# Hybrid encoder step on 8 cores: keys and values stored by chunk with eight more weight places, and row products in two passes by bank

## What was changed

Three things are changed.

1. `Kc` and `Vc` are laid out with the chunk outermost, so that the keys and the values of one group of two chunks each fill one stretch of 4 KB per partition. When a group of the recurrence is finished, these two stretches serve as places for weight pieces: eight more places over the four groups. `frelu`, which lay where the values are, moves to the recurrence's scratch. A piece now goes to the place that comes free first by the order of use (`place_loads`), where it went round a ring.
2. A row product can be done in two passes over its last `by` pieces, bank 0 in the first and bank 1 in the second. WB does so for its last 4 pieces (3 before), WO and the last feed-forward block for all 8 (3 before), F0 for all 8 (not at all before). The semaphore that frees a piece is signalled in the second pass.
3. The row sums of the norms, and the ScalarE operations on them, go by bank. The turn of bank 1, three or two late modulation pieces, the turn of the tails and the sum of bank 0 are placed between or inside the passes. The eight late modulation pieces stood behind WO; two of them now stand ahead of it, three behind it and three inside F0.

```diff
-BY_BANKS = 3
+WB_BY_BANKS = 4
-    Kc, Vc = sb("Kc", [P, HP, NCH, 2, CH], at=r_k), sb("Vc", [P, HP, NCH, 2, CH], at=r_v)
+    Kc, Vc = sb("Kc", [P, NCH, HP, 2, CH], at=r_k), sb("Vc", [P, NCH, HP, 2, CH], at=r_v)
-    frelu = [sb(f"frelu{i}", [P, SLOTS, QT], at=r_v + i * D * 4) for i in range(2)]
+    frelu = [sb(f"frelu{i}", [P, SLOTS, QT], at=r_ds + 8192 + i * D * 4) for i in range(2)]
-    raw_at += [sb(f"raw_x{i}", [P, D], at=r_k + i * D * 4)[:, :] for i in range(4)]
+    raw_at += [sb(f"raw_{'kv'[kv]}{g}", [P, D], at=(r_k, r_v)[kv] + g * D * 4)[:, :] for kv in range(2) for g in range(len(GROUPS))]
-    LATE_ADA = {B_WO: 2 * ADA_BURST}
+    LATE_ADA = {B_WB: 2, B_WO: 6}
...
+    def place_loads():
+
+        at = use_times()
+        free = {p: (2 * EARLY + p, ("ada0", p)) for p in range(RAW)}
+        free.update({p: (AFTER_V + p / 1000, ("kv_done", 0)) for p in range(RAW, RAW + MORE_RAW)})
+        for g in range(len(GROUPS)):
+            for n, p in enumerate((K_SLOT + g, V_SLOT + g)):
+                free[p] = (STEPS * (g + 1) - 0.5 + n / 10, ("group", g))
+        place, frees = {}, {}
+        for i in load_order:
+            if i in over_x:
+                place[i], frees[i] = K_SLOT + over_x.index(i), ("x", 0)
+                continue
+            p = min(free, key=lambda p: free[p][0])
+            place[i], frees[i] = p, free[p][1]
+            free[p] = (at[i], ("piece", i))
+        return place, frees
...
+            elif kind == "group":
+
+                sp.wait_ge(S["s_done"], GROUPS[by][0] + 3)
...
-        def last_steps(out, b, lhs):
-
-            for n, of_bank in enumerate(BANKS):
-                for k in range(KT - BY_BANKS, KT):
-                    last = rows_step(out, b, k, lhs[:, of_block(k), :], False, k == KT - 1, of_bank)
-                if n == 0:
+        def all_steps(out, b, lhs, by, start, stop, wait=None, beside=None):
+
+            beside = beside or {}
+            passes = [(None, range(SLOTS), range(KT - by))] + [(n, of_bank, range(KT - by, KT)) for n, of_bank in enumerate(BANKS)]
+            for n, of, ks in passes:
+                for k in ks:
+                    if (n, k) in beside:
+                        beside[n, k]()
+                    last = rows_step(out, b, k, lhs[:, of_block(k), :], start and k == 0, stop and k == KT - 1, of, wait if k == 0 else None)
+                if n == 0 and by and b in (B_WB, B_WO, B_F23):
                     last.then_inc(S["bank_done"], 1)
...
-        def sum_quarters(n):
-
-            pe.wait_ge(S["squares_done"], n + 1)
+        def sum_quarters(n, bank):
+
+            pe.wait_ge(S["squares_done"], 2 * n + bank + 1)
+            at, size = 12 + SLOTS * n + BANKS[bank][0], len(BANKS[bank])
             for q in range(4):
-                last = T_.matmul(B3[SR * q:SR * q + SR, QT:QT + SLOTS], like[:, :], stat[:, 12 + SLOTS * n:12 + SLOTS * n + SLOTS],
-                                 start=True, stop=True)
+                last = T_.matmul(row_sums(n, bank)[SR * q:SR * q + SR, :], like[:, :], stat[:, at:at + size], start=True, stop=True)
...
-        product("WB", B_WB, ogT, by_banks=True)
-        turn_banks("TYM", ym, "ym_done", "ym_turned")
-        product("WO", B_WO, ymT, wait="ym_ready", by_banks=True)
+        product("WB", B_WB, ogT, by=WB_BY_BANKS)
+        turn_bank("TYM", 0, ym, "ym_done", "ym_turned")
         pe.wait_ge(S["o_kept"], NQ)
-        late_ada(B_WO)
-        pe.wait_ge(S["s_done"], NCH + 1)
-        pe.wait_ge(S["tails_a"], 1)
-        T_.transpose(B2[0:NT_Q + NT_A, 0:P], tails[:, :], ident[:, :]).then_inc(S["tail_t"], 1)
-        sum_quarters(0)
-        turn_banks("THN", hn2, "hn2_done", "h2_turned")
-        product("F0", B_FF1[0], hT, wait="h2_ready")
+        late_ada(0, 2)
+        product("WO", B_WO, ymT, by=KT, wait="ym_ready", start_unit=False,
+                beside={(0, 3): lambda: turn_bank("TYM", 1, ym, "ym_done", "ym_turned")})
+        sum_quarters(0, 0)
+        late_ada(2, 3)
+        sum_quarters(0, 1)
+        turn_bank("THN", 0, hn2, "hn2_done", "h2_turned")
+        product("F0", B_FF1[0], hT, by=KT, wait="h2_ready",
+                beside={(0, 1): lambda: late_ada(5, 3), (0, 3): lambda: turn_bank("THN", 1, hn2, "hn2_done", "h2_turned"),
+                        (0, 5): turn_tails})
...
-        ff2(3, by_banks=True)
-        sum_quarters(1)
+        ff2(3, by=KT, beside={(1, 6): lambda: sum_quarters(1, 0)})
+        sum_quarters(1, 1)
...
-            for s in range(SLOTS):
-                if s in (BANKS[0][0], BANKS[1][0]):
-                    act.wait_ge(S["x_done"], 2 * n + (1 if s in BANKS[0] else 2))
-                at = 12 + SLOTS * n + s
-                ch.note(AC(squared[:, s, :], x_own[:, s, :], ACT.Square, accum_out=stat[:, at:at + 1]))
-            ch.wait()
-            AC(stat[:, 11:12], stat[:, 10:11], ACT.Copy).then_inc(S["squares_done"], 1)
...
+            for bank, of_bank in enumerate(BANKS):
+                act.wait_ge(S["x_done"], 2 * n + bank + 1)
+                for t in of_bank:
+                    at = 12 + SLOTS * n + t
+                    ch.note(AC(squared[:, t, :], x_own[:, t, :], ACT.Square, accum_out=stat[:, at:at + 1]))
+                ch.wait()
+                AC(stat[:, 11:12], stat[:, 10:11], ACT.Copy).then_inc(S["squares_done"], 1)
...
```

More of the change, by code:

```diff
@@ L248, in build @@
     x_full = [nc.alloc_semaphore(f"x_full{i}") for i in range(4)]
-    raw_full = [nc.alloc_semaphore(f"raw_full{i}") for i in range(RAW + MORE_RAW)] + x_full
+    raw_full = [nc.alloc_semaphore(f"raw_full{i}") for i in range(RAW + MORE_RAW)]
     ada0_full = [nc.alloc_semaphore(f"ada0_full{i}") for i in range(2 * KT)]
+    raw_full += x_full + ada0_full[0:len(GROUPS)]
     A = t_in
@@ L317, in part @@
         return SPLIT.index(i)
[L322 to L346, removed]
     part_place = [f % PARTS for f in range(N_SPLIT)]
-    raw_fills = {i: 16 * [raw_place[j] for j in load_order[:n + 1]].count(raw_place[i]) + (16 if i in extra_of else 0)
-                 for n, i in enumerate(load_order)}
     def lo_made(eng, f):
@@ L407, in ada_pieces, with use_times @@
         return [stream.index((ADA, 2 * KT + j)) for j in range(first, first + ADA_BURST)]
+    half_units = 2 * len(KV_UNITS)
+    load_order = [0]
+    for n in range(half_units):
+        load_order += [3 * (n + 1)] * (n + 1 < half_units) + [3 * n + 1, 3 * n + 2]
+    load_order += range(len(load_order), N_PIECES)
+    assert sorted(load_order) == list(range(N_PIECES)) and ADA_BURST == 4
+    over_x = (1, 2, 4, 5)
+    K_SLOT, V_SLOT = RAW + MORE_RAW, RAW + MORE_RAW + len(GROUPS)
+    EARLY, AFTER_V, TAIL = -10000, -1, 1000
+    def use_times():
+        at = {i: EARLY + n for n, i in enumerate(load_order)}
+        for step, u, k in mix:
+            for i in ([pos(MIX_BLOCK[u], k)] if u in MIX_BLOCK else ada_pieces(u) if u[0] == "A" else []):
+                at[i] = step
+        for i in range(pos(B_WA, 0), N_PIECES):
+            at[i] = TAIL + i
+        return at
+    def place_loads():
[14 more added lines that the diff above has]
+        return place, frees
+    raw_place, raw_freed_by = place_loads()
+    raw_fills = {}
+    for n, i in enumerate(load_order):
+        before = 1 if raw_place[i] >= K_SLOT else 0
+        raw_fills[i] = 16 * (before + [raw_place[j] for j in load_order[:n + 1]].count(raw_place[i]))
     def first_of_quarter(r):
@@ L474, in tokens, with row_sums @@
         return slice(s * SSTEP + fresh(s).start, s * SSTEP + SR)
+    def row_sums(n, bank):
+        at, where = (QT, B3) if bank == 0 else (0, (B0, B2)[n])
+        return where[:, at:at + len(BANKS[bank])]
     def slots(n):
@@ L504, in load @@
             i = load_order[n]
-            if i in extra_of:
+            kind, by = raw_freed_by[i]
+            if kind == "x":
                 sp.wait_ge(S["xt_ready"], KT)
-            elif in_ring.index(i) < RAW:
-                sp.wait_ge(S["ada_used"], raw_place[i] + 1)
-            elif raw_before[i] is None:
+            elif kind == "ada0":
+                sp.wait_ge(S["ada_used"], by + 1)
+            elif kind == "kv_done":
                 block_ready(sp, B_V)
                 sp.wait_ge(S["h_split"], KT)
-            elif raw_before[i] in SPLIT:
-                lo_made(sp, part(raw_before[i]))
-            else:
-                used(sp, raw_before[i])
-            if RAW + EXTRA <= n and i < pos(B_WA, 0):
+            elif kind == "group":
+                sp.wait_ge(S["s_done"], GROUPS[by][0] + 3)
+            elif by in SPLIT:
+                lo_made(sp, part(by))
+            else:
+                used(sp, by)
+            if RAW + len(over_x) <= n and i < pos(B_WA, 0):
                 back = load_order[n - AHEAD]
@@ L880, in group_scores @@
                 for p, hp, h, b, o in heads:
-                    k = Kc[:, hp, c0 + e, p, :]
+                    k = Kc[:, c0 + e, hp, p, :]
                     if c0 + e >= NCH - NQ:
@@ L935, in token_products @@
```

(68 more changed lines are left out.)

## What the kernel has to compute

```
h  = RMSNorm(x) * (1 + scale1(c)) + shift1(c)
P  = h @ w_in                       # split into pb, pc, ph, q, k, v, z, a, b, ga, gb
yA = W_aout( pb * dwconv3(pc * ph) )
yB = W_bout( GatedRMSNorm( GatedDeltaRule(conv4(q, k, v)), z ) )   # 8 heads, chunks of 64
x  = x + gate1(c) * W_o( sigmoid(ga) * yA + sigmoid(gb) * yB )
h  = RMSNorm(x) * (1 + scale2(c)) + shift2(c)
x  = x + gate2(c) * W2( relu(h W1)^2 )                             # d_ff = 4096
y  = RMSNorm(x) * (1 + scale_f(c)) + shift_f(c)
```

## Where the time went without the edit

| | us |
|---|---|
| median of 2 runs | 538.84 (537.28 to 540.4) |
| the profiled execution's own time | 533.87 |
| its span, slowest core (core 5) | 532.1 |
| spans of the other cores | 517.3 to 525.2 |
| TensorE busy, core 5 | 464.7 (87%) |
| VectorE busy | 202.6 (38%) |
| ScalarE busy | 129.6 (24%) |
| DMA, bytes moved | 126.08 MB, mean 237 GB/s |
| granted TensorE clock, mean of each core | 0.943 (core 5) to 0.965 |
| the same, core 5 from 420 to 440 us | 0.91 |
| DMA of core 5, 360 to 400 us | 167, then 129 GB/s |
| DMA of core 5, 420 to 500 us, in stretches of 20 us | 326, 346, 337, 335 GB/s, share 0.99 to 1.01 |

### One profiled run, no edit

The page is one execution under the profiler, slowest core; times in us unless marked ns, Lnnn a source line. Parts: engine busy times, 40 slices in busy tenths (PEclk is TensorE's granted clock), DMA queues, the critical chain, the costliest instruction groups (busy, mean ns, idle before and its releaser), DMA issues.

```text
span 532.1 us, 16363 instructions; the slowest of 8 cores (517.3 to 532.1 us)
## 1 busy us (share of the span) xinstructions
PE 464.7 (87%) x7447; PEld 306.5 (58%) x7447; DVE 202.6 (38%) x333; ACT 129.6 (24%) x257; POOL 67.9 (13%) x152
## 2 busy tenths in 40 slices
PE   0767999999996977997898899999799989999893
PEld 0414777777774645564565566666565656565451
DVE  0006847566607444574367035612631210000003
ACT  6735437633411212012300003030320211100001
POOL 7420000510002210042002310231000000000000
PEclk9955999999999897899799899999999989999997
DMA  8999736787867998568655865557159999999971
GB/s 229 324 324 329 214 129 230 238 225 246 264 232 251 289 314 241 160 145 199 235 155 154 275 196 160 200 166 226 42 178 271 295 309 365 334 331 330 348 293 33
DMA packets 43927, 126.08 MB, mean 237 GB/s; under 512 B 4697, under 2 KB 15682, under 8 KB 43858
## 3 DMA queue, kind: packets, MB, share of 16 engines
q1 hardware_dynamic: 40382, 120.28, 70.3%
q0 software_dynamic: 1632, 3.64, 3.2%
q10 hardware_dynamic: 1844, 1.11, 0.7%
HBM read 124.09 MB, written 0.92 MB: 235 GB/s over the span
## 4 chain that ended last, share of the span: by engine, by line
PE 76%; DMA 8%; DVE 6%; issue 4%; SPq 4%; ACT 1%; DVEq 0%
PE gp L989 27%; PE gp L700 15%; PE dp L989 6%; PE dp L913 5%; DMA raw<-in_w_ff 4%; DMA ada_w<-in_ada_w 4%; PE dp L718 4%; SPq L501 3%; PE dp L922 3%; PE dp L924 2%; PE dp L959 2%; PE dp L947 1%; PE dp L972 1%; PE gp L784 1%; PE dp L936 1%
## 5 line engine op out<-in xcount | busy, mean ns | idle before, releaser
L989 PE MATMUL gp<-raw,own_h 128*32 128x256 f32 x1344 | 90.1, 398 | 6.9 <-issue 6.9
L989 PEld LDWEIGHTS gp<-raw,own_h 128*32 128x32 f32 x1344 | 39.8, 113 | 34.4 <-issue 13.5
L700 PE MATMUL gp<-hn_hi,w_hi 128*128 128x512 f32 x112 | 45.8, 409 | 0.0
L1598 DVE TENSOR_TENSOR mm<-mm,dp 128x256 f32<-128x256 f32 x36 | 13.7, 418 | 83.0 <-PE dp L924 83.0
L989 PE MATMUL dp<-raw,f 128*32 128x256 f32 x768 | 43.3, 380 | 2.2 <-DMA raw<-in_w_ff 2.2
L989 PE MATMUL gp<-raw,hT 128*32 128x256 f32 x768 | 44.1, 389 | 0.6 <-ACT hT L1375 0.6
L700 PE MATMUL gp<-hn_lo,w_hi 128*128 128x512 f32 x112 | 44.3, 396 | 0.0
L700 PE MATMUL gp<-hn_hi,w_lo 128*128 128x512 f32 x112 | 44.3, 395 | 0.0
L1487 DVE SCALAR_TENSOR_TENSOR acc<-xp,vecs,acc 128x512 f32<-128x512 f32 x48 | 38.8, 808 | 1.7
L989 PEld LDWEIGHTS gp<-raw,hT 128*32 128x32 f32 x768 | 25.6, 113 | 17.9 <-issue 2.3
L645 POOL TENSOR_TENSOR nb<-at,lvl 128x512 f32<-128x512 f32 x20 | 26.9, 1353 | 69.9 <-DVE at L1583 46.0
(11 more groups left out here) (291 smaller groups left out, 633.6 us busy)
## 6 DMA issues: line engine op xcount, KB each, us to landing
raw<-in_w_in SPq DMA_DIRECT2D x72, 512.0 KB, 5.9
raw<-in_w_ff SPq DMA_DIRECT2D x64, 512.0 KB, 18.9
raw<-in_ada_w SPq DMA_DIRECT2D x28, 512.0 KB, 4.8
ada_w<-in_ada_w SPq DMA_DIRECT2D x16, 512.0 KB, 20.9
raw<-in_final_ada_w SPq DMA_DIRECT2D x16, 512.0 KB, 8.5
raw<-in_w_a_out SPq DMA_DIRECT2D x8, 512.0 KB, 4.2
raw<-in_w_b_out SPq DMA_DIRECT2D x8, 512.0 KB, 4.3
raw<-in_w_o SPq DMA_DIRECT2D x8, 512.0 KB, 5.3
```

The lines of the kernel that those rows point to most:

```text
L700: last = T_.matmul(out, lhs, rhs, start=start and n == 0, stop=stop and n == len(pairs) - 1)
L989: last = T_.matmul(out[SR * q:SR * q + SR, s, :], lhs[:, s * SSTEP:s * SSTEP + SR], w[:, q * QT:(q + 1) * QT], start=start and s % 2 == 0, ...
L1598: last = TT(m, m, cols(dp[:, 2 + t, 0:n * HP * CH], l, t), ALU.add)
```

## Expected

Behind the recurrence TensorE was taken to set the pace, with loads hidden except for 2.2 us of w_ff waits. Savings of 2.2 + 1.2 + 1.0 + 0.8 + 2.6 = 7.8 us gave 531 us, range 525.5 to 537.

## On the chip

Slower: a run takes 1.2% more time than it did.

The changed kernel takes 1.0125 times as long as the kernel before, with a 95% interval of 1.010 to 1.0151: slower by 1.25%. The forecast was 531 us, 1.4% less.

The account below looks back on a forecast made before the run.

Parts of the forecast that it names:

- the waits for the feed-forward weights w_ff: Last two second feed-forward blocks: earlier loads were to end TensorE's waits for w_ff, saving 2.2 us and not 12.
- the DMA share between 360 and 400 us: Before the second feed-forward blocks: DMA engines moved only 129 to 167 GB/s, so the stream could end about 12 us earlier.
- its way to the slower side: Loads filling the recurrence make another core late, or w_ff waits return: about 544 us; slower by over 2% 0.08.
- The joints between the products with w_b, w_o and F0: Passes by bank and late pieces: 1.2 us saved before w_o, 1.0 before F0, and 0.8 in F0.
- The 0.8 us for a higher clock in F0: F0 took 12.1 us at mean granted clock 0.91; shorter idle times before it were to give 0.8 us back.
- shorten the end by 2.6 us: Last product to last hn: 6.0 us, with about 3.4 left once bank 0 is summed beneath the second pass.
- A product in two passes needs its last piece early: Two-pass blocks: no place freed until the second pass, last piece needed after two thirds; w_ff waits might return, about 544 us.
- the 7.8 forecast: Whole kernel: total saving of 7.8 us, or 1.4%, from 2.2 + 1.2 + 1.0 + 0.8 + 2.6.

## Review

### Why the prediction was wrong

The main cause: the change adds eight places (buffers for one load of weights, 512 KB) that come free during the chunk recurrence. The loads into them delay TensorE's own supply of instructions there. The recurrence (from the first score product to the spread of the modulation rows behind w_a_out) grew from 226.9 to 235.2 us (mean of the 8 cores), with 4.7 us more of idle time in which TensorE waited for no other engine and no load that the profile names (the profile calls it issue), and 3.8 us more of busy time for the same work, at a granted clock that falls after the stalls. The end of the kernel, behind the first feed-forward block F0, gained 4.8 us, too little to pay for it, and the kernel became 1.25% slower.

What shows it (each recurrence is the mean of the 8 cores of one profiled execution, each ratio is against the kernel before):

- With everything of the change kept but the eight places never used, the recurrence took 226.9 us again.
- With spare loads into these places, which nothing reads, it took 233.9 us. So traffic alone brings back 7.0 of the 8.3 us, without any change of layout, order of use or passes by bank.
- With at most 2 loads outstanding everywhere up to w_o's, it took 220.9 us, and the time came to 0.992 (0.982 to 1.002). With that bound only behind the stage of keys and values, the changed kernel took 0.984 (0.972 to 0.996) of the kernel before, and with the same bound the two recurrences, with the change and without it, differ by 0.3 us.

That the stalls are late blocks of instructions is shown by their timing. From 160 us on, the changed kernel has 72 waits of more than 0.6 us without a releaser, on its 8 cores together. Each ended 1.2 to 1.6 us after a packet of 16 KB of the instruction queue (q8) had landed, and each stands a whole number of steps of about 127 matmuls, or 254 instructions with their weight loads, from the others; the 49 of the kernel before do the same, within 1.0 to 1.7 us. In the stall of 3.1 us on core 0, the packet started 10.6 us after the one before it, where 4 to 6 us is the rule in the kernel before at this place, and it took only 0.93 us itself. So the packet is late and not slow. No row tells when it was asked for; that it stands behind the weight loads is concluded from the runs above.

The Trainium skill, "Runtime: NRT & Kernel Launch", section "Instruction fetch mechanics", says that each sequencer refills its instruction memory in blocks of 16 KiB (256 instructions) over a DMA queue of its own while it runs the current one; the packet size and the distance between the stalls agree. It also calls the cost "mostly hidden". Here it is not: issue took 11.5 us of the recurrence before and 16.2 after, and the measurement decides.

The recurrence is where this hurts. In its dense stretches 127 matmuls take 4.3 to 5 us (core 0 of the kernel before), so a block of instructions is soon used up. Behind it they take about 7 us, and the stalls are rare there although the DMA engines are full.

A second sign is the time that other loads take beside the weights. Between 215 and 245 us on core 3, behind the first group of chunks, the load of the gate rows (eg) needed 12.6 us to land in the changed kernel and 3.8 us with the eight places unused, and TensorE's stall was 5.3 us against 1.2. The instruction queue moved 3 packets in this stretch in the changed kernel and 5 with the eight places unused. The rows of the DMA views (queue: packets, MB, share; then engine, op, count, KB, us to landing), first the changed kernel:

```profile
q8 instruction: 3, 0.05, 0.7%
...
raw_v<-in_final_ada_w SPq DMA_DIRECT2D x1, 512.0 KB, 10.2
eg<-gate_e POOLq DMA_DIRECT2D x1, 512.0 KB, 12.6
```
```profile
q8 instruction: 5, 0.08, 1.0%
...
eg<-gate_e POOLq DMA_DIRECT2D x1, 512.0 KB, 3.8
```

Step by step:

1. Eight more places were to move about 12 us of loads forward and end the waits for the feed-forward weights w_ff, worth 2.2 us. Right: counted from the end of the recurrence, the last piece of w_ff landed after 107.1 us in place of 120.5. The worth was larger than forecast: with the layout and the places alone the end went from 89.3 to 86.2 us, 3.1 us, with no wait for w_ff left in any core.
2. The loads that move forward were taken to cost nothing where they go. This was assumed without being said, and it is the step that failed. The forecast looked at the DMA share between 360 and 400 us and called it free. Most of the loads that moved went to the places freed behind the groups, next to the densest stream of instructions. The warning was in the profile: idle time put down to issue, 6.9 us before the row products of the mix on the slowest core, is on TensorE and in the stage that gets more traffic. The forecast named it in its way to the slower side, gave 0.08 to a loss of more than 2% and left it out of the sum. The recurrence became 8.3 us longer by it.
3. The joints between the products with w_b, w_o and F0 were to give 3.0 us. They gave 0.2 in the mean and 0.7 on the cores without a stall and with a clock of 1.00 throughout (41.9 to 41.2 us). One error was in reading the chain of waits: it leaves TensorE where bank 0 of w_b is done, not where w_b ends. The last product of w_b came 1.3 us later, so that the gap to w_o was 1.8 us and not 3.1: 1.1 of turns and 0.7 idle. Ahead of F0, 2.2 us were idle and not 2.4. The 0.8 us for a higher clock in F0 came from one core. Two of the 8 cores had 0.91 there before, and the other six 1.00; such a core takes 1.6 us longer (43.5 us without a stall, against 41.9), so the mean could gain 0.4 at most. In the changed kernel it was again two cores. Set against the kernel with the layout and the eight places alone, whose joints took 45.0 us with six cores at the lower clock there, the passes and sums gave 2.6 us; that is one execution of each.
4. The passes and sums by bank were to shorten the end by 2.6 us. They shortened it by 1.7 (86.2 to 84.5 us). It is the same misreading: the 6.0 us ran from the end of bank 0, and from the true last product, 1.2 us later, 4.8 were left. Now 3.1 us are left.
5. A product in two passes needs its last piece early, which might bring waits for w_ff back. True only without the eight places: there the waits went from 1.5 to 3.5 us. With them there were none.

Behind the recurrence the change gave 5.0 us of the 7.8 forecast; the rest of the miss is the recurrence. Where the added stalls are kept out of both kernels by the short queue, the change makes the mean span 8.0 us shorter (525.9 to 517.9). That this is close to 7.8 is luck: 7.2 of the 8.0 us are the end of the kernel, and 4.0 of these are waits for w_ff (7.7 against 3.7 us) that the short queue itself made longer, and more so in the kernel without the eight places.

What stays open: the two traces show a mean span longer by 2.9 us and a slowest core longer by 2.3 us, while the timed ratio of 1.0125 stands for about 6.7 us. One profiled execution of each is too few to compare slowest cores; the kernel before has cores from 517.3 to 532.1 us in a single one. Over more executions the loss is larger than in the two traces: the changed kernel has a mean span of 526.7 us and a slowest core of 534.6 over 37 of them, the kernel before 522.5 and 529.7 over the 9 whose spans are on record. Some stalls also stayed with two loads outstanding (3.7 us in the mean between 220 and 240 us, where the gate rows are loaded too), and their cause was not tried.

### What to carry to other kernels

Room in the DMA engines is not free if TensorE runs through many short instructions at the same time: before loads are moved into such a stage, look at the idle time put down to issue there, and bound the number of loads outstanding when buffers come free in bursts. More places and a shorter queue belong together: here the places alone cost 2.2%, the short queue alone changed nothing that the timing could show (1.004), and both with the passes by bank saved 1.6%. When a joint is sized from the chain of waits, check at which part of the block the chain leaves the engine; the engine may go on working for another bank.

### What the runs showed of the hardware that was not expected

- The stage with the same arithmetic took 220.9 to 237.2 us in the eight kernels; the lengths followed the weight loads beside it, and layout and passes made no difference that showed. With 4 outstanding, and no bound for w_a_out and what follows, issue took 11.5 to 16.7 us of it, with 2 outstanding 6.1 to 8.1 us.
- TensorE's instructions came in packets of 16 KB on a DMA queue of their own, one for about 127 matmuls with their weight loads. A late one stops the engine: over the eight kernels, 407 of 412 waits of more than 0.6 us without a releaser, from 160 us on, ended 1.0 to 1.9 us after such a packet had landed.
- A stall of TensorE costs more than itself: in the changed kernel 4.7 us more of idle time came with 3.8 us more of busy time for the same work. Around the stall of 3.1 us on core 0 the granted clock was 1.00 up to 350.5 us and 0.50 from 351 to 357 us, which makes the mean of 20 us 0.83 in place of 1.00. The Trainium skill, "TensorE: Matmul & The Clock Gate", section "Part 1: The HAM clock gate (the "warmup" mystery)", says that the engine gets 1.2 GHz after idle time and 2.4 GHz when warm; the 1.00 and 0.50 of this trace agree.
